# GpSimd in place of ScalarE for the squares of the second MLP, and their transposes one weight piece later

### What does this kernel compute?

```python
def sq_relu_mlp(xn, w_up, w_down):
    u = jax.nn.relu(xn @ w_up)
    return (u * u) @ w_down

for l in range(DEPTH):          # DEPTH = 2, D_MODEL = 1024, D_FF = 4096
    ...
    h = h + sq_relu_mlp(rms_norm(h, norm_mlp_g[l]), w_up[l], w_down[l])
return rms_norm(h, norm_f_g)
```

### Which lines change?

ScalarE only takes the ReLU; it now waits for GpSimd's product of two blocks earlier before it writes the ReLU buffer again. GpSimd multiplies the ReLU tile by itself. TensorE transposes after piece m = 2, where it was m = 1, and the high and low parts of the transposed squares move one weight piece later as well.

```diff
 # GpSimd
+            for b in range(8):
+                pool.wait_ge(relu_done, b + 1)
+                if b >= 2:
+                    pool.wait_ge(sqT_full, b - 1)
+                pool.tensor_tensor(tmp_s[:, b % 2, :], tmp_a[:, b % 2, :], tmp_a[:, b % 2, :],
+                                   ALU.mult).then_inc(sq_done, 1)
             pool.wait_ge(var4_done, 1)
...
 # ScalarE
-            def relu_squared(b):
+            def relu(b):
                 act.wait_ge(multiplied, UP1 + 4 * b + 4)
                 if b >= 2:
-                    act.wait_ge(sqT_full, b - 1)
+                    act.wait_ge(sq_done, b - 1)
                 act.activation(tmp_a[:, b % 2, :], bank[up1_bank(b)], ACT.Relu).then_inc(relu_done, 1)
-                act.wait_ge(relu_done, b + 1)
-                act.activation(tmp_s[:, b % 2, :], tmp_a[:, b % 2, :], ACT.Square).then_inc(sq_done, 1)
...
                 if b:
-                    relu_squared(b - 1)
+                    relu(b - 1)
                 split_hi(p)
                 split_hi(p + 1)
+                split_hi(p + 2)
                 if b:
                     squares_high(b - 1)
-                split_hi(p + 2)
                 split_hi(p + 3)
...
 # TensorE
-                    if b and m == 1:
+                    if b and m == 2:
                         transpose_squares(b - 1)
...
 # VectorE
                     split_lo(p + m)
-                    if b and m == 1:
+                    if b and m == 2:
                         squares_low(b - 1)
```

### Where does the old version spend its time?

How to read it: one execution, slowest core, us unless ns; L and a number is a source line. 1 busy time by engine, 2 the same in 40 slices (tenths; PEclk the granted TensorE clock), 3 DMA queues, 4 the chain that set the end, 5 groups by cost and what they waited for, 6 DMA issues and landing times.

```text
span 317.7 us, 4978 instructions; the slowest of 8 cores (310.3 to 317.7 us)
## 1 busy us (share of the span) xinstructions
PE 306.2 (96%) x1896; PEld 280.9 (88%) x1896; DVE 250.8 (79%) x341; ACT 219.0 (69%) x347; POOL 8.3 (3%) x23
## 2 busy tenths in 40 slices
PE   5899999999999999999999999999999999999992
PEld 3899999999999999999999888778888878989972
DVE  0159899999999768687666889788997887887864
ACT  3455777877667465756556588797998988757552
POOL 3000000110000000000002000000000000000000
PEclk9999999999999999999999999999999999999998
DMA  6996989799998877666755876076899999999801
GB/s 170 325 332 220 303 267 279 265 210 304 343 336 298 274 261 263 203 211 248 259 190 216 241 263 241 25 255 252 279 307 336 342 341 348 345 336 350 315 12 66
DMA packets 12519, 82.84 MB, mean 261 GB/s; under 512 B 1584, under 2 KB 2080, under 8 KB 2896
## 3 DMA queue, kind: packets, MB, share of 16 engines
q1 hardware_dynamic: 11888, 80.54, 74.6%
q0 software_dynamic: 608, 1.99, 3.4%
HBM read 81.21 MB, written 1.31 MB: 260 GB/s over the span
## 4 chain that ended last, share of the span: by engine, by line
PE 53%; issue 41%; DMA 2%; DVE 1%; ACT 0%; SPq 0%; POOL 0%; POOLq 0%
PE banks L621 28%; PE banks L628 18%; DMA x<-in_x_tok 2%; PE banks L600 2%; PE banks L612 1%; PE banks L683 1%; DVE acts L962 1%; PE banks L691 1%; PE banks L693 1%; PE banks L692 1%; PE banks L589 1%; PE banks L684 0%; DVE hT L968 0%; POOL rstd L327 0%; ACT h L570 0%
## 5 line engine op out<-in xcount | busy, mean ns | idle before, releaser
L943 DVE TENSOR_TENSOR split<-raw,split 128x1024 fp32r<-128x1024 f32 x148 | 176.8, 1222 | 32.8 <-ACT split L344 32.4
L344 ACT ACTIVATE split<-raw 128x1024 fp32r<-128x1024 f32 x148 | 151.4, 1052 | 42.2 <-PE banks L628 27.1
L621 PE MATMUL banks<-sq,split 128*128 128x384 f32 x256 | 50.9, 341 | 0.0
L621 PE MATMUL banks<-acts,split 128*128 128x384 f32 x256 | 50.8, 340 | 0.1
L621 PEld LDWEIGHTS banks<-acts,split 128*128 128x128 f32 x256 | 43.6, 189 | 0.8 <-DVE acts L962 0.5
L621 PEld LDWEIGHTS banks<-sq,split 128*128 128x128 f32 x256 | 43.5, 189 | 0.0
L628 PE MATMUL banks<-sq,split 128*128 128x192 f32 x256 | 33.1, 272 | 0.0
L628 PEld LDWEIGHTS banks<-sq,split 128*128 128x128 f32 x256 | 33.1, 191 | 0.0
L628 PEld LDWEIGHTS banks<-acts,split 128*128 128x128 f32 x256 | 32.6, 191 | 0.0
L628 PE MATMUL banks<-acts,split 128*128 128x192 f32 x256 | 32.6, 271 | 0.0
L691 PE MATMUL banks<-split,sq 128*128 128x256 f32 (+1 forms) x96 | 30.9, 322 | 0.5 <-DVE split L943 0.5
(11 more groups left out here) (143 smaller groups left out, 347.4 us busy)
## 6 DMA issues: line engine op xcount, KB each, us to landing
raw<-in_weights SPq DMA_DIRECT2D x74, 1024.0 KB, 8.2
pool_w<-in_pool_w SPq DMA_DIRECT2D x1, 1024.0 KB, 10.5
x<-in_x_tok SPq DMA_DIRECT2D x2, 448.0 KB, 5.4
diag_dram<-diag POOLq DMA_DIRECT2D x1, 768.0 KB, 11.1
bias<-diag_dram POOLq DMA_DIRECT2D x2, 256.0 KB, 12.3
gf_row<-in_norm_f_g POOLq DMA_DIRECT2D x1, 512.0 KB, 7.8
bands<-in_bands SPq DMA_DIRECT2D x2, 168.0 KB, 7.8
out_y<-h SPq DMA_DIRECT2D x1, 320.0 KB, 2.5
```

The lines of the kernel that those rows point to most:

```text
L344: act.activation(split[:, p % SPLIT, 0, :], raw[:, p % RAW, :], ACT.Copy).then_inc(w_hi, 1)
L621: pe.matmul(dst[:, 0:2 * L0], hi[:, c, :], moving[:, c, :], start=first and c == 0, stop=False)
L943: dve.tensor_tensor(split[:, p % SPLIT, 1, :], raw[:, p % RAW, :], split[:, p % SPLIT, 0, :].bitcast(F32), ALU.subtract).then_inc(w_lo, 1)
```

### How long did it take before?

| what | before |
|---|---|
| time, median of 3 runs (range) | 320.03 us (319.11 to 320.5) |
| span of the profiled execution, slowest core (all cores) | 317.7 us (310.3 to 317.7) |
| busy: TensorE / VectorE / ScalarE / GpSimd | 306.2 / 250.8 / 219.0 / 8.3 us |
| granted TensorE clock, mean of the slowest core | 0.995 |
| DMA, mean over the span | 261 GB/s |
| DMA in the seven slices from about 238 to 294 us | 307, 336, 342, 341, 348, 345, 336 GB/s |

### Did it help?

The kernel now needs 1.2% more time.

| what | before | after |
|---|---|---|
| median (range) | 320.17 us (319.11 to 320.5), 4 runs | 324.0 us (321.52 to 324.76), 4 runs |
| ratio, 95% interval | | 1.0123 (1.0083 to 1.0162) |
| span of the profiled execution | 317.7 us | 322.0 us |
| busy: VectorE / ScalarE / GpSimd | 250.8 / 219.0 / 8.3 us | 253.1 / 213.9 / 24.9 us |
| mean granted TensorE clock, slowest core | 0.995 | 0.988 |

What follows compares the result with a forecast made beforehand. The prediction took the weight stream, at 336 to 348 GB/s from 246 us on, to set the end. -1.0 us for late squares and +0.8 us given back made -0.2 us: 319.8 us, range 318.0 to 321.6 us.

Steps and rivals of the forecast that it cites:

- The product takes an estimated 0.9 to 1.8 us and is in time.: Second MLP's up projection, block 4 read: GpSimd's 128 x 512 product fits the about 1.9 us before the transposes are due.
- The slower case needs a product of over 3 us in each of seven blocks, 322.5 us.: Up projection: GpSimd's slow product, or VectorE's splits slowed beside it, stalls TensorE 0.5 us per block; slower given chance 0.12.
- The 1.0 us that was taken as their ceiling: Second MLP's up projection: TensorE lost 1.0 us in three waits for late squares, the most later transposes could directly return.
- the 1.0 us goes, and the stream of weights takes most of it back: Up projection gains 1.0 us; in the down projection TensorE then waits longer for the weight stream, giving back 0.8 us.
- their sum of -0.2 us: Whole kernel: -1.0 us from squares no longer late, +0.8 us given back to the weight stream, so -0.2 us.
- ScalarE's time buys nothing.: The 5.1 us of squares taken from ScalarE buys no earlier weight request that a full DMA could serve.

### Why was the prediction wrong?

**The outcome and its cause.** The forecast was no change, 319.8 us; the kernel took 324.0, ratio 1.0123 (1.0083 to 1.0162). About half of that is one event. GpSimd's first product (the square of the first block's ReLU) found VectorE in a run of splits (the subtractions that make the low parts of the weight pieces), and got its turn only when they were over. In the profiled execution it took 6.27 us instead of 1.04 on five of eight cores, the held-up ones. There TensorE stood still for 3.43 us, its clock was at half for 3.4 us on four of them and 6.8 us on the fifth, and the up projection took 52.4 to 53.5 us instead of 47.2. With VectorE kept off that one product by a semaphore the kernel took 321.04 us, against 319.32 for the kernel before on the same chip, ratio 1.0058 (1.0035 to 1.0081). The rest is likely TensorE's wait for the last product.

**"The product takes an estimated 0.9 to 1.8 us and is in time."** This is the step that failed. The size of the work was right: a product alone took 1.04 us. What was left out is the time until it gets its turn. A split reads two operands in SBUF, as the product does, and the two went one behind the other. On core 3 VectorE ran seven splits without a gap, and the product ended 0.90 us behind the last of them; on all eight cores it ended 0.90 us behind a split. A VectorE operation that was no obstacle was a low part of squares, which reads one operand from PSUM. On core 1:

```profile
234.63 1.09 POOL L332 TENSOR_TENSOR tmp_s<-tmp_a 128x512 f32<-128x512 f32 x1 [4.29 <-ACT tmp_a L543]
...
234.75 0.68 DVE L1167 TENSOR_TENSOR sq<-banks,sq 128x512 fp32r<-128x512 f32 x1
235.35 1.46 DVE L947 TENSOR_TENSOR split<-raw,split 128x1024 fp32r<-128x1024 f32 x1
```

The product ran at full pace through it, and the split behind it took 1.46 us instead of 1.21. The Trainium skill, SBUF — State Buffer, section "SBUF: two separate sides", says that VectorE and GpSimd share a port pair under an exclusive lock, taken also by a VectorE operation with two SBUF inputs, and that whoever starts first keeps it for the whole instruction. The trace agrees as far as that goes. It goes further in one point: on the held-up cores the product was issued 0.39 us into one split and waited for it and four more that began after it, so being there before them was not enough.

**"The slower case needs a product of over 3 us in each of seven blocks, 322.5 us."** The mechanism, GpSimd and VectorE in each other's way, was named, but priced as a small stall in every block. It was one stall of 3.43 us in one block, and what such a stall does to the clock was left out. The prediction read the fourth block and took it for all: around the first product VectorE lagged behind ScalarE with a backlog of ready splits, and nothing made it pause.

**It was not a one-time cost.** The Trainium skill, GPSIMD Engine Reference, section "Instruction dispatch", says that the first call of a freshly loaded kernel on GpSimd pays some 6 us, which would fit 6.27. Here it is ruled out. With an extra product 24 us earlier, that one took 1.04 us, and the next still took 6.27 on one of the 16 cores profiled. With the transposes back in their old place, and so ScalarE feeding VectorE one split less before it stopped, the held-up product took 5.13 us, shorter by one split (1.14 us); a loading cost would have stayed. And three of eight cores of the changed kernel's profiled execution had 1.73 us.

**Why it ends at all.** ScalarE works in order: the high parts of three weight pieces, then that of the transposed squares. It stopped there for 4.7 us, for want of the transposes; VectorE ran dry, and the product got its turn. With more high parts ahead of that point the product would, by this account, be held longer; that was not run.

**The later transposes.** Alone, without GpSimd, they left the time as it was: 319.51 us, ratio 1.0019 (0.9998 to 1.0039). The 1.0 us that was taken as their ceiling was idle time of the weight loads on one core, of which its matmuls lost at most 0.4 us (47.6 us for the up projection); the seven others ran it in the same 47.2 us with and without the change. So "the 1.0 us goes, and the stream of weights takes most of it back" had little to act on: the first term was too large and the second with it, and that their sum of -0.2 us agrees with this part alone is partly luck.

**The last block, the other part of the loss.** The prediction gave all eight products the same slack. The last block's transposes were not moved, and are due 2.7 us behind the block's end, in the down projection. On the three cores where the first product went well TensorE waited 1.4 to 1.9 us for the last one, which also lay behind a split (1.90 us instead of 1.04). That alone was not enough: on the held-up cores it took as long, and TensorE didn't wait for it. The difference is the ReLU, which began 0.1 us behind the block's end on these and 1.6 to 2.1 us behind it on the three others. Cores 3 and 1 (their blocks ended at 270.6 and 263.5 us):

```profile
270.69 0.59 ACT L543 ACTIVATE tmp_a<-banks 128x512 f32<-128x512 f32 x1
265.14 0.58 ACT L543 ACTIVATE tmp_a<-banks 128x512 f32<-128x512 f32 x1
```

On core 1 ScalarE had waited 6.0 us for weights in 218 to 270 us, on core 3 not at all. A late ReLU was there in the kernel before too, by 0.4 to 1.9 us; ScalarE's square of 0.63 us was short enough for it on all cores but one, the product of 1.9 us is not. With VectorE kept off the first product, all eight cores waited 1.3 to 2.3 us there, and 0.58% was left. In the profiled execution of that kernel the slowest core took 47.3 us for the up projection, as before, and lost its time behind it: 2.3 us in this wait and 1.7 to the 3.4 us at half clock that followed. The two slowest cores of an execution in which no first product was held up (320.86 us, with one more product ahead of it) did the same behind waits of 2.2 and 1.9 us. That this is the whole of what was left is likely and not shown: with those transposes one piece later as well, the wait was at most 0.9 us on the six cores at full clock, but the two timings of that kernel were made at lowered clocks (328.62 against 329.06 us, and 339.58 against 339.64) and have no interval.

**"ScalarE's time buys nothing."** This held. ScalarE had 5.1 us less to do, and where the first product wasn't held up the up projection took 47.2 us on two cores, as before, and 48.4 on the third. The seven DMA rates listed with the profile before, 307 to 348 GB/s, are those of 230 to 286 us, so the stream ran at 336 and more from 238 us on and not from 246; that changes nothing here. On the held-up cores the down projection took back some of the loss: 45.7 us from the last matmul of the up projection to the last of all, where the eight cores had 45.6 to 47.2 before, the slowest 46.8. TensorE waited for no split there, though ScalarE still waited 10.6 us for weights on core 3.

### What carries over to other kernels?

Before work goes to GpSimd, look at what VectorE does at that time, not only at how much GpSimd is idle. Here, where VectorE ran two-operand SBUF work back to back, a product of 1 us came 5 us late, and the cost was what TensorE lost by standing still plus what it then worked off at half clock. If such a product lies on TensorE's path, have VectorE wait for it by a semaphore, or place what needs it later (tried here for the last product only). And when a schedule is moved by one step for some blocks, check the first and the last block by themselves; here both went wrong.

### What did the runs show that was not expected?

- The same product at the same offset (0.39 us into a split) took 1.73 us on three cores and 6.27 on five of one execution, and with the extra product 1.73 us on all eight in one execution and 6.27 on one core of the next. There is nothing in between: of the 24 first products in these three executions 18 took 1.73 us and 6 took 6.27, so by these records the turn isn't settled anew at each split. The records show no difference ahead of it. What decides is open.
- One execution can speak for the wrong theory: with the extra product the fastest of four showed no held-up product at all, while the three others took 322.65 to 323.91 us.
- TensorE's clock fell to 1.2 GHz on all seven profiled cores that had a stop of 3.4 us or more for a product, at a time from 1.4 us before its end to 1.3 us after it, and stayed there for 3.4 us on five and 6.8 us on two. After the stop of 2.3 us for the last product (VectorE kept off the first) the granted clock was 0.69 over the four microseconds from 270 to 274; on core 2 of the same execution it stayed at full behind a stop of 2.0 us. With the extra product it fell behind one of 1.9 us.
